# Two-token row groups, an inverse without transposes of N, and decode products with the state behind the inverse's 64 level

**Trace summary.** One profiled execution on the slowest core, in us unless ns is written; L12 is line 12 of the kernel. 1 busy time (PEld: TensorE's weight loads), 2 busy tenths in 40 slices (PEclk: granted clock), 3 DMA queues, 4 the chain that ended last, 5 costly groups with the idle time before them and its releaser, 6 DMA issues.

```text
span 2873.6 us, 68820 instructions
## 1 busy us (share of the span) xinstructions
PE 2854.6 (99%) x25511; PEld 2781.0 (97%) x25511; DVE 1795.8 (62%) x2900; ACT 1417.1 (49%) x2141; POOL 150.7 (5%) x285
## 2 busy tenths in 40 slices
PE   8999999999999999999999999999999999999999
PEld 7999999999999999999999999999999999999999
DVE  7888788888886455555555444587555555554444
ACT  6666566565664444444444343566444444444343
POOL 1112112111110000000000000000000000000000
PEclk9999999999999999999999999999999999999999
DMA  7666656666556555555555555744555555555554
GB/s 226 189 178 188 191 166 194 181 177 188 160 182 198 187 188 178 181 180 178 182 179 180 183 180 181 221 151 130 171 182 179 179 182 178 180 182 179 182 180 152
DMA packets 521091, 518.97 MB, mean 181 GB/s; under 512 B 32128, under 2 KB 444201, under 8 KB 520665
## 3 DMA queue, kind: packets, MB, share of 16 engines
q1 hardware_dynamic: 519150, 510.34, 57.6%
q0 software_dynamic: 1152, 5.58, 0.6%
q10 hardware_dynamic: 594, 0.25, 0.0%
HBM read 492.12 MB, written 32.82 MB: 183 GB/s over the span
## 4 chain that ended last, share of the span: by engine, by line
PE 67%; issue 1%; ACT 0%; DMA 0%; DVE 0%; DVEq 0%; ACTq 0%; POOLq 0%
PE bank L498 11%; PE bank L503 11%; PE bank L499 11%; PE upper L503 11%; PE upper L498 11%; PE upper L499 11%; PE upper L1027 0%; PE upper L1052 0%; DMA x_res<-x_spill 0%; PE upper L1038 0%; PE upper L1089 0%; PE upper L1028 0%; PE upper L1055 0%; ACT scores L812 0%; PE upper L1042 0%
## 5 line engine op out<-in xcount | busy, mean ns | idle before, releaser
L477 DVE TENSOR_TENSOR w_lo<-w_raw,w_hi 128x1024 fp32r<-128x1024 f32 x858 | 1051.2, 1225 | 919.9 <-ACT w_hi L470 917.0
L470 ACT ACTIVATE w_hi<-w_raw 128x1024 fp32r<-128x1024 f32 x858 | 910.1, 1061 | 1241.6 <-PE bank L503 709.1
L498 PE MATMUL bank<-h_hi,w_hi 128*128 128x264 f32 x3168 | 829.6, 295 | 0.4 <-DVE h_lo L585 0.3
L499 PE MATMUL bank<-h_lo,w_hi 128*128 128x264 f32 x3168 | 794.8, 284 | 0.0
L498 PEld LDWEIGHTS bank<-h_hi,w_hi 128*128 128x128 f32 x3168 | 597.3, 189 | 21.3 <-issue 8.8
L499 PEld LDWEIGHTS bank<-h_lo,w_hi 128*128 128x128 f32 x3168 | 598.2, 189 | 1.3
L503 PE MATMUL bank<-h_hi,w_lo 128*128 128x264 f32 x3168 | 449.8, 284 | 0.0
L503 PEld LDWEIGHTS bank<-h_hi,w_lo 128*128 128x128 f32 x3168 | 412.1, 188 | 0.0
L498 PE MATMUL upper<-h_hi,w_hi 128*128 128x264 f32 x1456 | 361.7, 285 | 0.0
L499 PE MATMUL upper<-h_lo,w_hi 128*128 128x264 f32 x1456 | 361.4, 284 | 0.0
L498 PEld LDWEIGHTS upper<-h_hi,w_hi 128*128 128x128 f32 x1456 | 274.3, 188 | 0.0
(11 more groups left out here) (447 smaller groups left out, 3655.5 us busy)
## 6 DMA issues: line engine op xcount, KB each, us to landing
w_raw<-in_w_gate_up_dram SPq DMA_DIRECT2D x704, 256.0 KB, 2.9
w_raw<-in_w_in_a_dram SPq DMA_DIRECT2D x388, 256.0 KB, 3.2
w_raw<-in_w_down_dram SPq DMA_DIRECT2D x352, 256.0 KB, 2.9
w_raw<-in_w_out_a_dram SPq DMA_DIRECT2D x128, 256.0 KB, 3.1
s_dec<-in_state_delta_dram SPq DMA_DIRECT2D x32, 512.0 KB, 6.1
out_dram<-s_dec SPq DMA_DIRECT2D x32, 512.0 KB, 4.9
w_raw<-in_w_q_b_dram SPq DMA_DIRECT2D x64, 256.0 KB, 3.1
w_raw<-in_w_o_b_dram SPq DMA_DIRECT2D x64, 256.0 KB, 2.9
```

What stands on the lines that cost most here:

```text
L470: nc.scalar.activation(w_hi[:, s % SPL, :], w_raw[:, s, :], ACT.Copy).then_inc(hi_ready, 1)
L477: ops.tensor_tensor(w_lo[:, s % SPL, :], w_raw[:, s, :], w_hi[:, s % SPL, :].bitcast(F32), ALU.subtract).then_inc(lo_ready, 1)
L498: nc.tensor.matmul(bank[bk][:, 0:T], high(t), xh, start=first, stop=False)
L499: nc.tensor.matmul(bank[bk][:, 0:T], high(t), xl, start=False, stop=False)
```

**Starting point.**

| what | value |
|---|---|
| median of three runs | 2878.22 us |
| lowest and highest | 2877.65 and 2879.23 us |
| span of the profiled execution | 2873.6 us |
| its own time | not listed apart; 4.6 us lie between its span and the median |
| PE busy | 2854.6 us, 99% of the span |
| DVE busy, ACT busy | 1795.8 us (62%), 1417.1 us (49%) |
| POOL busy | 150.7 us (5%) |
| HBM read and written | 492.12 MB, 32.82 MB |

**Task.**

```python
# prompt, chunks: T = (I + A)^-1, A strictly lower triangular
a_mat = where(strict, einsum(kb, k) * decay, 0)
t_mat = triangular_solve(a_mat + eye, eye, lower=True)
u = t_mat @ (v * beta);  w = t_mat @ (kb * exp(gc))
def chunk_step(S, xs):
    v_new = u_n - w_n @ S
    o_n = q_n @ S + intra_n @ v_new
    S = S * exp(gl_n) + k_n^T @ v_new
# decode, one token per sequence, state S of that sequence and head
S = S * exp(g_t)
kv_mem = k_t @ S
S = S + outer(k_t, (v_t - kv_mem) * b_t)
o = q_t @ S
```

**Modification.** What it does, by parts:

1. N is no longer transposed (line 1975 and the copy to Nm go). Steps 8, 11 and 13 use NT and the transposed inverse Tm as moving side instead. ACT makes a swapped copy Us of two of the blocks in step 7, and copies the 64 blocks into UF in step 12 rather than 11, since step 11 of PE still reads NT; it waits for `inv_pe` 9 there. DVE transposes the new quarters in step 12 (one instruction, `inv_dve` 14), and step 13 of PE waits for that. ACT copies one 64 block in step 13 (`inv_act` 8).
2. Rows of a token pair: each group of 32 partitions holds two tokens, in four parts of two rows. Columns of constants (0, 1 and -1) pick parts, so scaled copies and fused operations over all 128 partitions replace those on 32 or 96 partitions, and the gather product (line 2062), its copy (line 2419), and POOL's masked keys (line 1459) go. kmask is now two 128 x 128 copies of ACT (step 17) and two operations of DVE (step 18).
3. The transposes of k and v stand in step 11. DVE reads them in step 12, behind the transpose of the quarters (three operations, `dec_dve` 1 to 3). The products with the state stand in step 13, directly behind those of the 64 level, and wait for `dec_dve` 3 and the state's load.
4. The eight rank-1 updates are eight products with 32 rows of weights each, in four row tiles of the array, into four banks, all in step 21. `early` waits for the first four additions of DVE (`outer_dve` 4), since it writes the first of these banks.
5. One more small DVE operation at setup; `dec_pe` counts to 3, `inv_pe` to 12, `dec_dve` to 9 in a group.

```diff
@@ ACT, step @@
                 elif n == 7:
-                    act.wait_ge(inv_pe, 13 * G + 6)
+                    act.wait_ge(inv_pe, 12 * G + 6)
                     nc.scalar.activation(twos(Um), pair23, ACT.Copy).then_inc(inv_act, 1)
-                    act.wait_ge(inv_pe, 13 * G + 7)
-                    nc.scalar.activation(Nm[:, :, :], B[0][:, :], ACT.Copy).then_inc(inv_act, 1)
-                elif n == 11:
-
-                    act.wait_ge(inv_dve, 15 * G + 10)
+                    for b in range(2):
+                        at, to = slice(HP * b, HP * (b + 1)), slice(HP * (1 - b), HP * (2 - b))
+                        m = nc.scalar.activation(Us[to, :, :], pair23[at, 1, :].rearrange("p (m n) -> p m n", m=2), ACT.Copy)
+                    m.then_inc(inv_act, 1)
+                elif n == 12:
+
+                    act.wait_ge(inv_pe, 12 * G + 9)
                     for b in range(2):
                         at = slice(HP * b, HP * (b + 1))
                         m = nc.scalar.activation(UF[at, :, at], Um[at, :, :], ACT.Copy)
                     m.then_inc(inv_act, 1)
-                elif n == 12:
-                    act.wait_ge(inv_pe, 13 * G + 11)
-                    nc.scalar.activation(Tm[HP:P, 2:4, :], Tm[0:HP, 2:4, :], ACT.Copy).then_inc(inv_act, 1)
                 elif n == 13:
+                    act.wait_ge(inv_dve, 15 * G + 13)
+                    nc.scalar.activation(Um[0:HP, 0:2, :], UF[HP:P, 0:2, HP:P], ACT.Copy).then_inc(inv_act, 1)
...
+                elif n == 17:
+
+                    act.wait_ge(dec_dve, 9 * G + 1)
+                    for r in range(2):
+                        m = nc.scalar.activation(kmask[:, r, :], dec_k, ACT.Copy, scale=k_first[r])
+                    m.then_inc(dec_act, 1)
@@ PE, step @@
-                    for m_ in range(4):
-                        m = nc.tensor.transpose(B[0][:, m_ * P:(m_ + 1) * P], NT[:, m_, :], ident)
-                    m.then_inc(inv_pe, 1)
...
                 elif n == 11:
 
-                    inv(inv_dve, 10)
+                    inv(inv_dve, 11)
...
+                    pe.wait_ge(dec_padded, 5 * G + 5)
+                    for i, m_ in enumerate((1, 2, 0)):
+                        nc.tensor.transpose(B[1][:, i * P:(i + 1) * P], kv_pad[:, m_, :], ident)
+                    nc.tensor.matmul(B[1][:, 3 * P:3 * P + NB], kv_pad[:, 0, :], qk[:, 0, NP:T], start=True,
+                                     stop=True).then_inc(dec_pe, 1)
...
                 elif n == 13:
 
                     inv(inv_act, 7)
-                    inv(inv_dve, 13)
+                    inv(inv_dve, 14)
...
+                    pe.wait_ge(dec_dve, 9 * G + 3)
+                    pe.wait_ge(s_loaded, 32 * G + 32)
+                    for r in range(2):
+                        for c in range(4):
+                            b, at = 4 * r + c, P * r + 32 * c
+                            m = nc.tensor.matmul(B[1][32 * c:32 * c + 32, 0:2 * P], kq_diag[:, at:at + 32],
+                                                 s_dec[:, :, b, :], start=(r == 0), stop=(r == 1),
+                                                 tile_position=(0, 32 * c))
+                    m.then_inc(dec_pe, 1)
...
-                    pe.wait_ge(dec_dve, 11 * G + 5)
-                    nc.tensor.matmul(B[1][:, 0:2 * P], gather, kq_rows[:, :, :], start=True, stop=True).then_inc(dec_pe, 1)
...
                 elif n == 21:
-                    pe.wait_ge(kmask_ready, G + 1)
-                    pe.wait_ge(dec_dve, 11 * G + 11)
+                    pe.wait_ge(dec_dve, 9 * G + 9)
                     pe.wait_ge(seq_act, 2 * G + 2)
-                    outer(0).then_inc(outer_pe, 1)
+                    pe.wait_ge(dec_act, 3 * G + 3)
                     pe.wait_ge(seq_dve, 7 * G + 7)
-                    outer(1).then_inc(outer_pe, 1)
-                elif n == 22:
-                    pe.wait_ge(outer_dve, 16 * G + 4)
-                    outer(2).then_inc(outer_pe, 1)
+                    for r in range(2):
+                        for c in range(4):
+                            at = slice(32 * c, 32 * c + 32)
+                            m = nc.tensor.matmul(B[c][:, r * 2 * P:(r + 1) * 2 * P], kmask[at, r, :], dec_dr[at, :, :],
+                                                 start=True, stop=True, tile_position=(32 * c, 0))
+                            if r:
+                                m.then_inc(outer_pe, 1)
                 elif n == 23:
                     pe.wait_ge(outer_dve, 16 * G + 8)
-                    outer(3).then_inc(outer_pe, 1)
@@ PE, early @@
                 if G is not None:
-                    pe.wait_ge(dec_act, 2 * G + 2)
-                    pe.wait_ge(seq_dve, 7 * G + 5)
+                    pe.wait_ge(outer_dve, 16 * G + 4)
@@ DVE, step @@
                     elif n == 12:
-                        got(11)
+                        got(10)
                         dve.wait_ge(inv_act, 9 * G + 7)
                         for b in range(2):
                             at = HP * b
-                            m = ts(UF[at:at + QP, :, at + QP:at + HP], m4(B[1][at:at + QP, 0:P]), -1.0, None, ALU.mult)
+                            m = ts(UF[at:at + QP, :, at + QP:at + HP], m4(B[2][at:at + QP, 0:P]), -1.0, None, ALU.mult)
                         m.then_inc(inv_dve, 1)
+                        own(13)
+                        nc.vector.transpose(Tm[QP:HP, :, 0:QP], UF[0:QP, :, QP:HP]).then_inc(inv_dve, 1)
+                        dve.wait_ge(staged, 3 * G + 3)
+                        dve.wait_ge(dec_pe, 3 * G + 1)
+                        nc.vector.tensor_copy(dec_k, B[1][:, 2 * P:3 * P]).then_inc(dec_dve, 1)
+                        tt(dec_d, h2(B[1][:, 0:2 * P]), sc_eb[:, :, 1].unsqueeze(2).broadcast_to([P, 2, P]),
+                           ALU.mult).then_inc(dec_dve, 1)
+                        tt(dec_qk[:, :], B[1][:, 3 * P:3 * P + NB], key_sel, ALU.mult).then_inc(dec_dve, 1)
...
                 elif n == 17:
                     dve.wait_ge(seq_pe, 7 * G + 4)
                     for h in range(2):
                         stt(rhs[:, h, :], B[0][:, h * P:(h + 1) * P], sc_n[:, h:h + 1], vtok[:, h, 1, :],
                             ALU.mult, ALU.add).then_inc(seq_dve, 1)
 
-                    dve.wait_ge(dec_pe, 4 * G + 2)
-                    nc.vector.tensor_copy(kq_rows[:, :, :], h2(B[1][:, 0:2 * P])).then_inc(dec_dve, 1)
```

219 lines of the change are left out of this document (98 added, 121 removed).

**Estimate beforehand.** PE was taken to bound the kernel if it still ends last. Terms -0.41 + 2.3 - 0.07 - 0.55 = +1.27 us a turn, with first turn +1.0 and last -0.1, gave 2896.8 us, range 2886 to 2905.

**Effect.**

| | median us | lowest to highest | runs |
|---|---|---|---|
| before | 2878.72 | 2877.65 to 2879.51 | 4 |
| changed | 2902.51 | 2900.30 to 2902.77 | 4 |

A forecast was written before the change was run, and what follows sets the result against it.

The forecast's parts named there:

- Transposes of N: PE's four transposes of N and ACT's copy go, nothing waits: -0.41 us a turn.
- Step 13: PE waits 0.9 us for DVE's transposed quarters, then 0.4 ahead of the state products: together +2.3 us a turn.
- Moved transposes: Steps 15 and 11: transposes of k and v change place at one price, 0.
- Steps 17 and 18: 1.00 us of products leaves PE, but step 18 waits for rhs: -0.07 us a turn instead of -1.00.
- Gather and end of turn: Gather and rank-1 savings up to the sums, limited by ACT's chain to line 1675: -0.55 us a turn.
- Rank-1 updates: End of turn: eight row-tiled products take 0.6 us where eight took 0.95, bounds 0.5 to 1.35.
- `early`'s wait on DVE: End of turn: the new wait of `early` for four DVE additions lies inside the -0.55 us.
- The clock: PE rests four times a turn in the DeltaNet layer; no clock price kept, taken as a rival.
- PE alone decides: Rival: ACT's copies and rhs come in time, all saved work comes back, -1.2 us a turn, 2859; chance 0.05.
- The chain of step 17 gives way: Rival: ACT's and DVE's work before step 18 isn't a chain, the 1.00 comes back, 2883 us; chance 0.07.
- Row tiles one after another: Rival: rank-1 row tiles don't run side by side, 1.35 instead of 0.6, +1.8 us a turn, 2905; chance 0.08.
- the clock falls: Rival: a 7 us stretch at half clock per turn adds 50 us, 2945; chance 0.02.

The follow-up runs named there:

- Run 1: Changed kernel, with ACT's two copies of the 64 level into UF ahead of its split of chunk 7 instead of behind it: 2881.31 us.
- Run 3: Changed kernel, with two full fp32 products of 128 x 256 repeated by PE in step 17 as extra work: 2902.83 us.
- run 2: Changed kernel, with DVE making the right-hand side of step 17 ahead of the convolution taps: 2886.58 us.
- run 10: Changed kernel with 64 level copies ahead of the split, right-hand side ahead of the taps, and state products back in step 17: 2866.71 us.
- run 11: On top of run 5, DVE's four additions for the first bank come ahead of its split of chunk 11: 2873.54 us.
- run 6: On top of run 5, ACT makes the logarithm and exponential of the turn's end ahead of its split of the second last chunk: 2879.93 us.
- Run 8: On top of run 5, the eight row-tiled rank-1 products are made twice over, output the same: 2864.77 us.
- run 5: Changed kernel with both ACT's 64 level copies ahead of the split of chunk 7 and DVE's right-hand side ahead of the taps: 2864.91 us.
- run 4: Changed kernel, with the products with the decode state back in step 17, with the two DVE additions that read them: 2883.83 us.
- run 9: On top of run 5, the same eight rank-1 products issued row tile by row tile instead of round by round: 2864.67 us.
- run 7: Changed kernel with 64 level copies ahead of the split of chunk 7 and the state products back in step 17: 2865.82 us.

**Why the prediction came out as it did.**

The sign held, and so did the mechanism of the two big terms, step 13 and step 18: work that goes from PE uncovers waits for ACT and DVE. The time fell into the range, 5.7 us above the forecast. One term, the end of the turn, was mis-sized and its row misread. Step by step, a hand-over being the time from the end of an operation to the start that waited for it:

- **Transposes of N, -0.41:** measured -0.39.
- **Step 13, +2.3:** measured +2.29. That it fits so well is in part luck, since its parts were off against each other. The chain was 0.12 longer (PE starts line 2017 at 3.06 behind step 12, not 2.94): the hand-overs to DVE took 0.04 and 0.03 as assumed, but the one to PE 0.15. The second wait was 0.19, not 0.4, because the decode rows take 0.69 from 525.41 on, not 0.8, and the 64 level ended later. Run 1 shows the cause of both: with nothing but ACT's copies moved, they are gone.
- **Moved transposes, 0:** measured 0 (1.53 in both).
- **Steps 17 and 18, -0.07:** measured -0.05. Run 3 shows from the other side that PE's work there is free, run 2 that DVE's order of taps and right-hand side is what ends the wait.
- **Gather and end of turn, -0.55:** this is the term that was mis-sized: -0.29 from step 18 to the sums. It was worked out as 0.42 that ACT could move up plus 0.13 of slack of PE. The 0.42 was the time by which ACT's split waits for PE. It moves up only by what PE gains ahead of it, and that was 0.36: the split moved from 5.87 to 5.51 behind step 18 and still waits 0.43 for PE, and the logarithm moved by 0.37. PE gained less than the gather's 0.44, because now it stops ahead of step 18: the second product of line 2063 starts 0.21 behind the first there, and 0.11 behind it in run 10, where PE doesn't stop. The 0.13 was read from line 2096 starting 0.17 behind the logarithm, less 0.04 for a hand-over. But PE wasn't waiting there. It came from product to product without a pause, so its own work set that start. In the changed kernel it does wait, and starts 0.25 behind the logarithm. So the logarithm's 0.37 came back as 0.29. The 0.04 taken for a hand-over to a PE that stands was too small by 0.21 at this place.
- **The sums behind that wait:** not in the prediction. The second product of line 2100 starts 0.30 behind the first, where it was 0.23 behind in line 2096: +0.07. It is the same slower start behind a stop.
- **Rank-1 updates:** they run side by side as taken, and PE's own work at the end of the turn shrank by more than the 0.35 forecast. Without waits line 2110 has 0.25 of excess (run 11) and line 2100 0.89 (run 6), which with the 0.64 of line 2090 makes 1.78 instead of 2.23: -0.45. This is told to show where it went; it is no further term. Waits of 0.57 (0.26 ahead of line 2110, 0.31 ahead of and in line 2100) took their place, so the group is 2.35 where it was 2.23.
- **`early`'s wait on DVE, "lies inside that":** it does in the changed kernel, since the logarithm comes behind ACT's split anyway. Run 8 shows that PE is ahead of DVE there, by at least 0.24 in run 5, and run 11 that the wait was 0.40.
- **The clock:** as kept, no price.

These add up to +1.63 a turn, where the table has +1.58 for this turn and the fourteen middle turns have +1.61. The forecast had +1.27 for them, which makes 4.7 of the 5.2 us by which the difference to before was taken too small (18.6 instead of 23.8); the end of the turn with its sums (0.26 and 0.07 a turn) is 4.6 of these. The first turn grew by 1.41, not by 1.0, and the last by -0.1, as forecast.

The rivals: PE alone decides (2859, 19 us faster) was wrong by itself, though run 5 gains 12.7 of the 19 us once both lists are put right. The chain of step 17 gives way was tested in runs 2 and 3: it gives way only to another order on DVE. Row tiles one after another is ruled out by run 8. That the clock falls is ruled out by the granted clock of 1.00.

**What to carry to other kernels.**

Where one engine is never idle, the trace of before shows no waits, yet every product removed from it can uncover one: look at when the deliverer of the next operand ends, not at how busy it is, and look whether the bound engine paused ahead of that start. Where it did not, the distance between the two says nothing of what it may gain. Where it will have to wait, add what a stopped PE takes to start again, 0.06 to 0.25 us here. Before such work is removed or moved, put the operation that delivers for the bound engine ahead of the bulk work on its own engine (here two ACT copies ahead of a split, and DVE's right-hand side ahead of taps): moving these entries turned +23.8 us into -12.7. And do that only where the bulk work isn't itself the next thing waited for: the same kind of edit on a stretch in which DVE runs without a rest cost 15 and 9 us.

**What was not expected of the hardware.**

- Eight products of 32 rows, 128 columns of weights and 256 moving columns in four row tiles start in two rounds 0.22 us apart and need 0.51 us; further rounds come at 0.12 us each (runs 5 and 8). Two rounds issued tile by tile take the same (run 9). The 0.1 us more of the first round, and as much behind the last, stand beside a change of shape; no run tells whether that is their cause.
- From the end of an operation on DVE or ACT to the first product of a PE that waits for it: 0.06 (526.10 to 526.16 and 537.98 to 538.04), 0.15 (525.38 to 525.53) and 0.25 us (548.82 to 549.07). Each is the same within 0.01 in every turn of the changed kernel from 100 to 860 us, and the last is 0.25 or 0.26 in nearly all turns of runs 1 to 5 and 8. A PE that never stopped started line 2096 only 0.17 behind the end of the same logarithm (532.82 to 532.99). Which of them applies isn't explained here.
- Behind a stop, the second product follows the first later than in a stream without one: 0.21 instead of 0.11 (line 2063, the changed kernel and run 10), 0.30 instead of 0.22 (line 2100, the changed kernel and run 6).
- The first step 1 comes at 70.9 to 72.7 us in five profiles of kernels that are the same up to there (the changed kernel and runs 1, 3, 4 and 7).
